# A ninth weight slot used once, logits on two halves of the columns, and the last expert's up weights in two transfers

**Profiler page.** One profiled execution on the slowest core, in us unless ns is written; L12 is line 12 of the kernel. 1 busy time (PEld: TensorE's weight loads), 2 busy tenths in 40 slices (PEclk: granted clock), 3 DMA queues, 4 the chain that ended last, 5 costly groups with the idle time before them and its releaser, 6 DMA issues.

```text
span 1320.0 us, 17790 instructions
## 1 busy us (share of the span) xinstructions
PE 1142.3 (87%) x7341; PEld 659.7 (50%) x7341; DVE 510.1 (39%) x817; ACT 280.4 (21%) x444; POOL 56.8 (4%) x68
## 2 busy tenths in 40 slices
PE   7999999999999998789778877977787797779777
PEld 7888888878884444324323323432242252324223
DVE  6546677775443443213222222322131232213223
ACT  7445576684430000100000000000000000000000
POOL 3000011401100000000000000000000000000000
PEclk9999999999998888978888878887897888888877
DMA  9955554636658999999999999999999999999995
GB/s 321 290 189 178 158 174 149 235 128 221 256 225 340 429 432 431 430 429 433 432 433 430 430 434 431 433 432 431 430 433 434 430 433 430 432 433 432 431 429 210
DMA packets 83712, 471.61 MB, mean 357 GB/s; under 512 B 7138, under 2 KB 68176, under 8 KB 69200
## 3 DMA queue, kind: packets, MB, share of 16 engines
q1 hardware_dynamic: 83664, 470.94, 87.5%
HBM read 468.83 MB, written 2.10 MB: 357 GB/s over the span
## 4 chain that ended last, share of the span: by engine, by line
PE 53%; DMA 39%; DVE 5%; ACT 1%; issue 1%; POOL 1%; DVEq 0%; SPq 0%; ACTq 0%
DMA twin<-in_w_up 17%; DMA twin<-in_w_gate 16%; PE banks L1420 16%; PE banks L1642 9%; PE banks L1422 8%; PE banks L1689 6%; DMA twin<-in_w_down 5%; PE banks L1621 4%; PE banks L1591 4%; PE banks L1607 3%; DVE x_acc L1292 2%; PE banks L1441 1%; PE banks L1362 1%; DVE up_sb L1305 1%; POOL h_tok L510 1%
## 5 line engine op out<-in xcount | busy, mean ns | idle before, releaser
L1642 PE MATMUL banks<-twin,x_exp 128*32 128x512 f32 x1792 | 260.2, 706 | 84.9 <-DMA twin<-in_w_gate 68.4
L1292 DVE TENSOR_TENSOR x_acc<-x_acc,banks 128x512 f32<-128x512 f32 x256 | 158.7, 683 | 348.7 <-PE banks L1591 348.5
L1420 PE MATMUL banks<-hT,w_split 128*128 128x512 f32 x576 | 204.4, 400 | 0.1
L944 DVE TENSOR_TENSOR w_split<-ring,w_split 128x1024 fp32r<-128x1024 f32 x116 | 146.7, 1284 | 116.0 <-ACT w_split L631 115.7
L1642 PEld LDWEIGHTS banks<-twin,x_exp 128*32 128x32 f32 x1792 | 51.3, 119 | 243.2 <-issue 136.3
L1422 PE MATMUL banks<-hT,w_split 128*128 128x256 f32 x576 | 161.2, 280 | 0.0
L1689 PE MATMUL banks<-twin,hidT 128*32 128x512 f32 x864 | 144.9, 832 | 18.0 <-DVE hidT L1311 10.7
L631 ACT ACTIVATE w_split<-ring 128x1024 fp32r<-128x1024 f32 x116 | 121.7, 1060 | 125.2 <-PE banks L1422 125.1
L1420 PEld LDWEIGHTS banks<-hT,w_split 128*128 128x128 f32 x576 | 108.3, 188 | 25.9 <-issue 0.3
L843 ACT ACTIVATE y_item<-banks 64x512 f32<-64x512 f32 x32 | 18.9, 590 | 481.4 <-PE banks L1689 481.4
L1422 PEld LDWEIGHTS banks<-hT,w_split 128*128 128x128 f32 x576 | 108.8, 189 | 0.2
(11 more groups left out here) (238 smaller groups left out, 926.7 us busy)
## 6 DMA issues: line engine op xcount, KB each, us to landing
twin<-in_w_gate SPq DMA_DIRECT2D x28, 4096.0 KB, 32.4
twin<-in_w_up SPq DMA_DIRECT2D x28, 4096.0 KB, 32.2
twin<-in_w_down SPq DMA_DIRECT2D x27, 4096.0 KB, 32.3
ring<-in_w_in SPq DMA_DIRECT2D x20, 2048.0 KB, 9.2
ring<-in_w_down SPq DMA_DIRECT2D x10, 2048.0 KB, 18.2
ring<-in_w_out SPq DMA_DIRECT2D x8, 2048.0 KB, 8.4
ring<-in_w_gate SPq DMA_DIRECT2D x8, 2048.0 KB, 12.6
ring<-in_w_up SPq DMA_DIRECT2D x8, 2048.0 KB, 14.9
```

The source lines that it names most:

```text
L944: dve.tensor_tensor(w_lo[:, k], src, w_hi[:, k].bitcast(F32), ALU.subtract).then_inc(lo_ready, 1)
L1292: dve.tensor_tensor(dst, dst, b_comb[n][:, :], ALU.add).then_inc(acc_done, 1)
L1420: pe.matmul(dst[:, 0:2 * PW], stationary[:, 0, cols], moving.rearrange("p s n -> p (s n)"), start=(k == 0 and cc == 0), stop=False)
L1642: ins = pe.matmul(dst[SLOTS * j:SLOTS * (j + 1), :], x_exp[:, c, cols], weights[:, cc * F:(cc + 1) * F], start=(c < 4), stop=(c >= KC - 4))
```

**Starting point.**

- time, median of 3 runs: 1320.85 us (1320.15 to 1323.23)
- the profiled execution's own time, its span: 1323.06 us, 1320.0 us
- busy share of TensorE, VectorE, ScalarE, GpSimd: 87%, 39%, 21%, 4%
- mean granted clock of TensorE: 0.895 of full speed
- moved: 471.61 MB, mean 357 GB/s
- chain that ended last, by engine: PE 53%, DMA 39%, DVE 5%

**Computes.**

```python
x = x + y @ w_out[l]                      # y: 256 x 2048, w_out: 2048 x 2048
h2 = rmsnorm(x, norm_ffn[l])
# hierarchical_moe(h2): the router's logits, 4 groups and 32 experts
grp_logits = (xt @ w_rg).astype(jnp.float32) + b_rg.astype(jnp.float32)
exp_logits = ((xt @ w_re).astype(jnp.float32) + b_re.astype(jnp.float32)).reshape(t, N_GROUPS, EXPERTS_PER_GROUP)
...                                       # top-1 group, top-2 experts in it
hid = jax.nn.silu(xb @ w_gate[e]) * (xb @ w_up[e])   # w_gate, w_up: 2048 x 512 an expert
return hid @ w_down[e]                               # w_down: 512 x 2048 an expert
```

**Modification.** A ninth slot, `starter`, lies over the second half of `y_parts` and takes the piece m = 8 of the first quad, once; the pieces behind it move one slot on, so piece 9 asks for one used half instead of two, and so on up to piece 16. Piece 6 waits for two quarters of the last projection block less. The first four pairs of the second quad ask for the last users of their new slots (halves 19, 21, 23 and 24 instead of 18, 20, 22 and 24), and SyncE's second quad is unrolled. The small buffers that lay there move elsewhere (`y_item` and `give` are each split in two). The logits of a block's two chunks go to two halves of the array's columns and of the bank's partitions, and a product with `fold_halves` adds the halves where a transpose was. The last expert's up weights come as two transfers of 2 MB, as its down weights do already.

```diff
@@ -117,20 +117,20 @@
         y_parts = at("y_parts", [KC, 2, SEQ], F32R, o)
         y_hi, y_lo = y_parts[:, :, 0, :], y_parts[:, :, 1, :]
         x_exp = at("x_exp", [KC, QI * SLOTS], F32, o)
-        y_item = at("y_item", [2, DB], F32, o + 8192)
-        give = at("give", [2, TILES, P], F32, o + 12288)
-        o += KC * SEQ * 4
+        o += 8192
...
         pick = at("pick", [TILES, QI, SLOTS], F32, o + 5120)
...
-        rank_item = at("rank_item", [TILES, NI], F32, o + 8192)
-        gate_item = at("gate_item", [TILES, NI], F32, o + 8704)
-        small = at("small", [640], F32, o + 9216)
-        logitsT = at("logitsT", [SEQ], F32, o + 12288)
-        chosen = at("chosen", [TILES, QI, SLOTS], F32, o + 13312)
+        rank_item = at("rank_item", [TILES, NI], F32, o + 7168)
+        gate_item = at("gate_item", [TILES, NI], F32, o + 7680)
+        o += KC * SEQ * 4 - 8192
+        starter = at("starter", [KC * PW], F32, o)
+        y_item1 = at("y_item1", [DB], F32, o)
+        give1 = at("give1", [TILES, P], F32, o + 2048)
         o += KC * SEQ * 4
...
+        logitsT = at("logitsT", [SEQ], F32, o + 6 * SEQ * 4 + 4 * SEQ * 4)
+        chosen = at("chosen", [TILES, QI, SLOTS], F32, o + 6 * SEQ * 4 + 5 * SEQ * 4)
...
-        w_rt = at("w_rt", [KC, NG + NE], F32, o + 1024)
-        o += 1024 + KC * (NG + NE) * 4
+        NR = NG + NE
+        HALF = P // 2
+        w_rt_all = at("w_rt", [(KC - 1) * NR + HALF], F32, o + 1024)
+        w_rt = w_rt_all[:, 0:KC * NR].rearrange("p (c g) -> p c g", c=KC)
+        small = at("small", [592], F32, o + 1024)
+        fold_halves = at("fold_halves", [NR], F32, o + 1024 + KC * NR * 4 + P)
+        o += 1024 + KC * NR * 4 + P + 160
...
+        y_item0 = at("y_item0", [DB], F32, o + 2688)
...
-        assert base + o + 2688 + 2144 <= 229344
+        give0 = at("give0", [TILES, P], F32, o + 2688 + 2144)
+        assert base + o + 2688 + 2144 + 1024 <= 229344
+        y_item, give = [y_item0, y_item1], [give0, give1]
...
+        STARTER = MOE_RING
+        def slot_of(m):
+            return m if m <= STARTER else (m - STARTER - 1) % MOE_RING
         def place_of(k, i):
-            return MOE_ORDER[(PARTS * k + i) % MOE_RING]
-        def piece_count(q, k, i):
-            rounds = (PARTS * k + i) // MOE_RING + 1 + MIX_USES[place_of(k, i)]
-            return q * (16 * PER_QUAD // MOE_RING) + 16 * rounds
+            return MOE_ORDER[slot_of(PARTS * k + i)]
+        def begun(m):
+            return m == STARTER
+        def uses_of(m):
+            return len([e for e in range(m + 1) if not begun(e) and slot_of(e) == slot_of(m)])
+        def slot_user(s):
+            return max(m for m in range(PER_QUAD) if not begun(m) and slot_of(m) == s)
...
         def half_place(q, k, part, h):
-            if first_quad(q):
-                return place_of(k, (part + 2 * h) if part < 2 else 4 + h)
             return MOE_ORDER[2 * twin_of(k, part) + h]
         def half_landed(q, k, part, h):
-            if first_quad(q):
-                return piece_count(q, k, (part + 2 * h) if part < 2 else 4 + h)
             if h == 1:
-                return 16 * (PER_QUAD // MOE_RING + 1 + MIX_USES[half_place(q, k, part, h)])
+                s = 2 * twin_of(k, part) + h
+                return 16 * (uses_of(slot_user(s)) + 1 + MIX_USES[half_place(q, k, part, h)])
             return q * (16 * PER_QUAD // MOE_RING) + 16 * ((3 * k + part) // (MOE_RING // 2) + 1
                                                            + MIX_USES[half_place(q, k, part, h)])
         def apart(q, k, part):
-            return closing_quad(q) and k == QI - 1 and part == 2
+            return closing_quad(q) and k == QI - 1 and part >= 1
+        def first_piece(k, part, h):
+            return PARTS * k + ((part + 2 * h) if part < 2 else 4 + h)
         def half_of(q, k, part, h):
-            if first_quad(q) or apart(q, k, part):
+            if first_quad(q):
+                m = first_piece(k, part, h)
+                return starter[:, :] if begun(m) else ring[MOE_ORDER[slot_of(m)]][:, :]
+            if apart(q, k, part):
                 return ring[half_place(q, k, part, h)][:, :]
             return twin[twin_of(k, part)][:, h * KC * PW:(h + 1) * KC * PW]
...
                 def item_pieces(k, e):
                     for i in range(PARTS):
                         m = PARTS * k + i
-                        if first_quad(q) and m < 2:
+                        if m < 2:
                             sp.wait_ge(y_split, 4)
-                        elif first_quad(q) and m < 6:
+                        elif m < 6:
                             sp.wait_ge(lo_ready, 4 * (N_MIX - 6 + m) + 4)
-                        elif first_quad(q) and m < 8:
+                        elif m == 6:
+                            sp.wait_ge(quarter_used, 4 * N_MIX - 2)
+                        elif m <= STARTER:
                             sp.wait_ge(quarter_used, 4 * N_MIX)
                         else:
-                            sp.wait_ge(piece_used, q * PER_QUAD + (m - MOE_RING + 1))
-                        place = place_of(k, i)
+                            sp.wait_ge(piece_used, m - STARTER if m <= STARTER + MOE_RING else m - MOE_RING + 1)
                         src = piece_source(i, e)
-                        sp.dma_start(ring[place][:, :].rearrange("p (c n) -> p c n", n=src.shape[2]),
-                                     src).then_inc(piece_in[place], 16)
+                        dst = starter if begun(m) else ring[place_of(k, i)]
+                        sp.dma_start(dst[:, :].rearrange("p (c n) -> p c n", n=src.shape[2]),
+                                     src).then_inc(starter_in if begun(m) else piece_in[place_of(k, i)], 16)
...
                         j = twin_of(k, part)
                         width = F if part < 2 else D
-                        sp.wait_ge(piece_used, q * PER_QUAD + 2 * (3 * k + part) - 6)
+                        if second_quad(q) and 3 * k + part < 4:
+                            sp.wait_ge(piece_used, max(slot_user(2 * j), slot_user(2 * j + 1)) + 1)
+                        else:
+                            sp.wait_ge(piece_used, q * PER_QUAD + 2 * (3 * k + part) - 6)
                         if apart(q, k, part):
                             for h in range(2):
                                 place = MOE_ORDER[2 * j + h]
                                 sp.dma_start(ring[place][:, :].rearrange("p (c n) -> p c n", n=width),
-                                             piece_source(4 + h, e)).then_inc(piece_in[place], 16)
+                                             piece_source((part + 2 * h) if part < 2 else 4 + h, e)).then_inc(
+                                                 piece_in[place], 16)
                         else:
...
             quad(0)
-            with sp.Fori(1, QUADS - 1) as q:
+            quad(1)
+            with sp.Fori(2, QUADS - 1) as q:
                 quad(q)
             quad(QUADS - 1)
...
+            pool.memset(fold_halves[:, :], 0.0)
+            pool.memset(w_rt_all[:, KC * NR:], 0.0)
...
+            pool.affine_select(out=fold_halves[:, :], in_=fold_halves[:, :], compare_op=ALU.not_equal, fill=1.0,
+                               base=0, pattern=[[-1, NR]], channel_multiplier=1)
             for j in range(P // SLOTS):
+                if j == 1:
+                    pool.affine_select(out=fold_halves[:, :], in_=fold_halves[:, :], compare_op=ALU.not_equal, fill=1.0,
+                                       base=-HALF, pattern=[[-1, NR]], channel_multiplier=1)
...
                 if j + 1 < P // SLOTS:
-                    ordered(pool.iota(small[:, 0:1], [[0, 1]], base=0, channel_multiplier=0,
+                    ordered(pool.iota(table_scratch[:, 7:8], [[0, 1]], base=0, channel_multiplier=0,
...
-                act.activation(give[:, k % 2], b_fold[:, 2 * P:4 * P].rearrange("p (t s) -> p t s", t=TILES),
+                act.activation(give[k % 2][:, :, :], b_fold[:, 2 * P:4 * P].rearrange("p (t s) -> p t s", t=TILES),
...
-                act.activation(y_item[0:P // 2, k % 2, :], b_down[0:P // 2, :], ACT.Copy).then_inc(y_out_act, 1)
+                act.activation(y_item[k % 2][0:P // 2, :], b_down[0:P // 2, :], ACT.Copy).then_inc(y_out_act, 1)
...
-            dve.tensor_copy(logitsT[0:NG + NE, :], bank[AUX + 2][0:NG + NE, 0:SEQ]).then_inc(logitsT_ready, 1)
+            dve.tensor_copy(logitsT[:, :], bank[AUX + 2][:, 0:SEQ]).then_inc(logitsT_ready, 1)
...
-                dve.tensor_copy(y_item[P // 2:P, k % 2, :], b_down[P // 2:P, :]).then_inc(y_out_dve, 1)
+                dve.tensor_copy(y_item[k % 2][P // 2:P, :], b_down[P // 2:P, :]).then_inc(y_out_dve, 1)
...
                 for c in range(2):
-                    ins = pe.matmul(logits_bank[0:NR, 0:SEQ], w_rt[:, 2 * k + c, :], x2T[:, k % 2, c, :],
-                                    start=(k == 0 and c == 0), stop=(k == N_OUT - 1 and c == 1))
```

(31 more changed lines are left out.)

**Effect.** The edit saved 0.72% of the run time.

The changed kernel took 1312.08 us (median of 4 runs, 1310.38 to 1313.56), and the kernel before, timed beside it, 1321.86 us (4 runs): a ratio of 0.9928, 95% interval 0.9916 to 0.9940, which is 9.5 us less (7.9 to 11.1). The profiled execution took 1310.38 us, with a span of 1308.6 us.

What follows compares the result with a forecast made beforehand. From about 400 us on, the transfer of the expert weights at 431 GB/s was taken to bound the kernel. The terms 4.9 + 2.3 + 0.6 = 7.8 us off 1320.85 gave 1313 us, between 1309.5 and 1317.

Steps and rivals of the forecast that it cites:

- The slot saves its bytes, 4.9 us: Idle queue before the first release: one more 2 MB piece moves there, 4.9 us less behind that release at 431 GB/s.
- No new gap where the second quad's first pairs are released one half later: Start of the second quad: later releases open no new gap, as TensorE's first wait for weights there is at 551.94 us.
- The logits overlap on two halves of the columns, 2.3 us, by which the first release comes earlier: Projection's column blocks: the two logit products overlap, 0.45 us off each of five blocks, first release 2.3 us earlier.
- The last up weights in halves let the up products start 0.6 us sooner: End of the kernel: with a half landed earlier, the last up products start about 0.6 us sooner.
- The rest, to which the sum gave nothing: Remaining edits: no term in the sum; GpSimd's added constants were expected to fall into its idle time.

**Why the prediction was right.**

The forecast was 1313 us, and 1312.08 us were measured. The main cause is the ninth slot: with it left unused, and all else as changed, the kernel took 1317.33 us. With the slot as the only one of the three parts (slot, logits on halves, last up weights in halves) it took 1316.41 us, and with none of the three 1320.77 us, against 1321.5 to 1322.2 us for the kernel before. So about half of the 9.5 us belong to 2 MB that move while the weight queue would stand idle. The forecast's sum was 7.8 us and the gain 9.5; that the time came within 1 us is partly luck, as the kernel before measured 1.0 us above the 1320.85 us that the sum started from.

- **The slot saves its bytes, 4.9 us: right.** The first release is the first issue of weights that has to wait until TensorE has used a slot. In the three traces with eight slots the weights take 880.3 to 881.3 us from it to the last expert's gate products; in the five with the ninth slot 875.35 to 877.5 us, four of them within 0.3 us of each other. 2.097 MB at the 431 GB/s that were moved from 900 to 1280 us, with the DMA engines full, are 4.87 us. By the ratios to the kernel before, the slot is worth 4.8 us when it is taken out of the changed kernel and 4.0 us when it is put into the kernel with none of the three parts.
- **No new gap where the second quad's first pairs are released one half later: right, and one old gap went.** TensorE's first wait for weights in the second quad came at 543.93 us, and the queue was full ahead of it (432 GB/s from 470 to 540 us). Unforeseen: with eight slots the rate could sink near 422 us (328 and 344 GB/s from 420 to 424 us in two traces, 0.8 to 1.0 us lost). In both the granted clock was 0.69 to 0.70 from 410 to 420 us, the first expert's halves were used late, and piece m = 12, which waits for one of them, was issued at 420.4 to 420.7 us. With the ninth slot alone the clock there was 0.69 as well, but that piece was issued at 413.3 us and the rate stayed at 422 GB/s. One trace with the slot (877.5 us above) still ran at 385 GB/s, which explains 0.4 of its 2.1 us more; the rest of them stays open.
- **The logits overlap on two halves of the columns, 2.3 us, by which the first release comes earlier: right in size, only in part by that path.** A block's logits fell from 0.98 to 0.58 us in the chain, 0.40 us and not 0.45, and five blocks lie in the stretch that TensorE fills: 2.0 us. The Trainium skill, on its page "TensorEngine Tiling (Array Packing)", section "Theoretical Speedup", gives up to 2x where the small dimension is at most 64; 0.98 / 0.58 = 1.7 here, so the trace agrees. With the logits as before and all else as changed the kernel took 1314.88 us, which puts the overlap at 2.6 us; the two intervals leave about 2.3 us either way. The same edit in a kernel with the last up weights in one transfer made 4.1 us (1316.41 us with the old logits, 1312.31 us with the new). Some of this lies outside the trace: a run's time is 1.70 to 1.89 us longer than its span, from the first to the last recorded instruction, in all 22 runs with the new logits, and 2.22 to 3.06 us longer in the 51 with the old, 0.8 us less in the mean. What takes this time isn't shown.
- **What that step left out: the earlier end of the projection doesn't reach the release whole.** Shorter logits leave TensorE waiting for VectorE and ScalarE three times behind the projection (busy 3.25 of 5 us instead of 4.92), and in two of three executions with these gaps the granted clock then fell: 0.72 from 385 to 390 us in the changed kernel's, where the idle products ahead of the router's ranks, which only keep TensorE busy, took 6.34 instead of 4.73 us, on the path to the first release. From the end of the projection to that release it is 17.9 us with the old logits, 18.1 with the new ones at full clock and 19.7 with the clock lowered, so a lowered clock takes back nearly all of the 2.0 us. With the gaps filled by seven more idle products the clock stayed at 1.00, but so it did once with the gaps open, and the time (1311.80 us) can't be told from the changed kernel's. So what the fall costs in the time isn't shown, nor how the overlap's 2.6 us come together. The Trainium skill's page "TensorE: Matmul & The Clock Gate", section "What's actually happening", has the low clock as the default that activity lifts. The two traces with a fall fit that; the third, with the same gaps and no fall, shows that such gaps need not lower the clock.
- **The last up weights in halves let the up products start 0.6 us sooner: the wait went, its worth isn't shown.** The up products start at 1281.31 us with no wait, 1.98 us behind the start of the fold ahead of them. The 0.6 us were the size in one trace: in the four with one transfer the wait was 0, 0.61, 0.64 and 2.08 us, where the last expert's first gate half had taken 3.64, 3.41, 3.38 and 1.92 us. Whenever they waited, the up products started 9.7 us behind the gate products, which is what 4.19 MB take at 431 GB/s (9.73 us); with halves they started after 7.6 to 9.2 us. With one transfer and all else as changed the kernel took 1312.31 us, 0.2 us more, which no interval here tells from nothing; the same edit with the old logits made 1.5 us (1316.41 against 1314.88 us), within the noise too. From the last gate's start to the end it took 37.3 to 38.6 us in four traces with one transfer and 34.8 to 37.8 us in four with halves. The single trace after, at 34.8 us, is the shortest of all, and its whole 11.4 us below the trace before must not be taken for the gain.
- **The rest, to which the sum gave nothing: not quite nothing, and open.** With slot, logits and halves all undone, the moved buffers, the earlier piece m = 6 and the longer SyncE program still gave a ratio of 0.9989 (0.9980 to 0.9998), 1.5 us. None of them was run alone. The earlier piece can hardly be it, as the queue in that trace stands idle from about 391 to 400 us whatever the order ahead; this is argued, not shown. By the ratios the parts, each undone by itself, and the rest come to 4.8 + 2.6 + 0 + 1.5 = 8.9 us, within the interval of the 9.5 us.

**What to carry to other kernels.**

In a kernel that ends in a full stream of transfers, look for the last idle stretch of the queue: a byte moved there comes off the end at the stream's rate (2.1 MB at 431 GB/s are 4.9 us; 4.0 and 4.8 us were measured), and a buffer that is free for one use only is enough for it. Then what brings the first release forward carries through: in four of the five traces with the ninth slot it came between 398.1 and 400.0 us, and the way from it to the last gate took 875.35 to 875.62 us each time. So time what stands between the free buffer and the release, idle products that hold the clock included. Room for some 8 us of transfers is still there after this change (102 and 46 GB/s from 390 to 400 us); it has no buffer to fill it.

**What the hardware showed unexpectedly.**

- The same projection product (512 columns) ran at two paces, both with a granted clock of 1.00: a median of 399 ns from 28 to 84 us in the trace before and 391 ns in the trace after, and 392 ns before and 395 ns after from 84 to 120 us. With the same instructions the projection's end moved by 1.7 us from one execution to another (378.69 to 380.42 us in four traces with the new logits), as much as the smaller parts of this change are worth.
- The 16 records of a half part (half of an expert's gate, up or down weights), which took 1.92 us at a granted clock of 1.00 (2.4 GHz) and 3.64 us at 0.50 (1.2 GHz), took anything from 1.92 to 3.64 us for the last expert's first gate half, which follows a wait for weights in every trace. From that half to the end it took 34.8 to 38.6 us, a spread of 3.8 us in which such half parts at the lower clock have a share.
